# Attention output by eight full-width products over doubled values, and two blocks of weight loads asked for at other points of the sync queue, in a two-layer decoder with product-key experts

## The chip, the cores and the metric

One Trainium2 chip, eight of its cores, one launch. Each core computes the output of 32 of the 256 positions, and reads for it what it needs of the earlier ones; no core talks to another. The metric is the device time of the slowest core, in microseconds. Engines are named as the profile names them: PE (TensorE) with its weight loads PEld, DVE (VectorE), ACT (ScalarE), POOL (GpSimd), SP (SyncE), whose queue issues the weight DMAs.

## The reference, cut to what matters

Two layers. Layer 0 mixes by a gated linear recurrence (HGRN2), layer 1 by sliding-window attention whose keys and values come from the output of layer 0. Behind each mixer stand a residual and a layer norm, then a channel mixer that picks 16 experts for each of 8 heads out of 16,384 by product keys, and gathers one row of a table U and one of a table V for each expert that it picks:

```
s1, i1 = lax.top_k(s[:, :, 0], K); s2, i2 = lax.top_k(s[:, :, 1], K)      # K = 16, keys 128 + 128
top_s, j = lax.top_k(cand, K); idx = take(cidx, j); gate = softmax(top_s)
a = einsum('td,thkd->thk', x, u_tab[idx]); w = gate * gelu(a)
out = einsum('thk,thkd->td', w, v_tab[idx])
```

The attention that the change touches (W = 128, 4 key/value heads, groups of 4 query heads, head width 64):

```
q = rope(h @ w_q);  k, v = shared_kv(h0)
p = softmax(mask(q k^T * HD**-0.5) with a sink logit per head)
o = einsum('bnhgqk,bnkhd->bnqhgd', p, v);  mix = o @ w_o
h = layernorm(ALPHA * h + mix);  h = layernorm(ALPHA * h + peer(h))
```

## The kernel before, in words

All five engines run hand-written instruction lists; the order is that of the code, and semaphores tie the lists together. Each core holds 160 positions: 128 earlier ones ("a", rows of `h_a`) and its own 32 ("b"), which lie as four quarters of the width D = 1024 on 128 partitions (`h_b`).

**The weight stream.** All dense weights come as 46 units of 1 MiB (128x2048 f32) through a ring `raw` of eight places (`RING`). `load(u)` in the SP list first waits until unit u-8 has been used (`unit_done >= u - 7`), then issues the DMA. Units 28 and 29 are the shared key/value weights (`U_KV`), 30 to 33 layer 1's query projection (`U_WQ`), 34 to 37 its output projection (`U_O1`), 38 to 45 the second expert-query projection (`U_PQ1`). The SP list asks for 30 to 37 when `dots` has reached 160 (`sp.wait_ge(dots, 5 * SLOTS)`), then for a small norm table, for 38 to 41, for the second set of keys (1 MiB, `keys_t`) and for 42 to 45. By the ring, units 36 and 37 wait for the key/value units to be used, 38 to 41 for the four query units, and 42 to 45 for the four output units one by one.

**The gather phase.** The expert work goes by slots. Layer 0 has 160 of them (four units of 32 slots for the 128 earlier positions, a fifth, `u = 4`, for the core's own), layer 1 has 32. For each slot POOL issues two indirect DMAs of 512 KiB, `u_rows` and `v_rows` (`rows`, line 370), into rings of six rows each. DVE multiplies the U row with the state and sums (`dot_group`, line 1292, semaphore `dots`), ACT takes the gelu, DVE makes a diagonal weight (`weight_group`, line 1305, semaphore `weights`), and PE adds the V row (`add_row`, lines 697 and 701, semaphore `v_used`). POOL's list takes U and V gathers in turn, two slots at a time, each behind a wait for its ring place (`dots` for U, `v_used` for V). Behind slot 147 PE turns `h_a`, and computes keys and values of the 128 earlier positions into one bank (`row_unit`, line 428); ACT copies that bank to `kv_a`.

**Layer 1's attention.** Behind the last sum (slot 159) come the norm of the own positions (`norm_b`), their turning, their keys and values (line 748), the queries (`quarter_unit`, line 592), a folding product (line 755), turns (lines 758, 762), the logits (line 768), the softmax on DVE and ACT, the turning of the probabilities (lines 774, 775) and the output products (lines 786, 787). These are 16: for each of four key/value heads and each of two parities of query heads, one over the 128 earlier keys and one over the own 32, with 64 columns of values as weights and 64 strided columns of probabilities moving. An even head's output lands on partitions 0 to 63, an odd one's on 64 to 127, so that the bank is at once what the output projection needs, and one ACT copy (line 986) brings it to `aoT`. Then come the output projection (line 592 again), `norm_b`, the turning of `h_b`, and 32 products for the expert queries (line 800), whose result is all that layer 1's expert choice waits for.

Of the kernel before, what the change touches and what calls it, by code (L numbers as in the profile page):

```python
# [16 lines left out]
F32 = mybir.dt.float32  # L17
# [4 lines left out]
ACT = mybir.ActivationFunctionType  # L22
AX = mybir.AxisListType.X

P = 128
# [3 lines left out]
OWN = SEQ // CORES  # L29
WIN = P + OWN  # L30
PAST = SEQ - WIN
DC = D // P
# [6 lines left out]
QUART = D // PARTS  # L39
QH = 16  # L40
KVH = 4
GRP = QH // KVH
HD = D // QH
KV = KVH * HD
# [33 lines left out]
SLOTS = 32  # L78
GROUP = 2
NG = SLOTS // GROUP  # L80
UNITS = 6
# [3 lines left out]
ROWS = 6  # L85
MASK_UNIT = 4

CHOICE = {2: ("keys", 0), 3: ("keys", 1), 5: ("pairs", 0), 6: ("pairs", 1), 8: ("experts", 0), 10: ("experts", 1)}
LAST_PAIRS, GATES = 6, 12

PQ_ORDER = (2, 3, 0, 1, 4, 5, 6, 7)
# [19 lines left out]
def build(nc, xT, x_a, x_b, positions, first_key, stream, keys, lb, norm_w, sinks, ln, ln_b, tables_u, tables_v,  # L111
          out):
    with ExitStack() as ctx:
# [3 lines left out]
        def sem(name):  # L117
            return ctx.enter_context(nc.semaphore(name))

        def overlaid(name, *groups):  # L120
# [3 lines left out]
            def lay(stack, name, groups):  # L124
# [62 lines left out]
             ("expert", [P, UNITS, SLOTS], I32), ("dot", [P, UNITS, SLOTS], F32),  # L187
             ("gelu", [P, UNITS, SLOTS], F32), ("weight", [P, ROWS, P], F32), ("kv_a", [P, 2 * KV], F32),
             ("kT2", [P, KVH, WIN], F32), ("rt", [P, 4, KVH, HALF], F32), ("logit", [P, KVH, WIN], F32),
# [4 lines left out]
        C = overlaid(  # L194
            "queries", [("q_t", [P, NHC, WIN], F32)],
            [("kv_b", [P, 2 * KV], F32), ("kv_sum", [P, 2 * KV], F32), ("q_row", [P, QUART], F32),
             ("q4T", [P, KVH, GRP, OWN], F32), ("pT_a", [P, KVH, P], F32), ("q1_row", [P, 512], F32)])
        pT_b = sb("pT_b", [P, KVH, P])
# [5 lines left out]
        def banks(b):  # L204
# [35 lines left out]
            sem("kva_done"), sem("kva_read"), sem("kvb_copied"), sem("kvb_done"), sem("kvb_read"),  # L240
            sem("aq_read"))
        roped, a_turned, a_read = sem("roped"), sem("a_turned"), sem("a_read")
        logits, shifted, exps, probs, p_turned, p_read, a_out, a_copied = (
# [28 lines left out]
        def _(sp):  # L272
# [42 lines left out]

            sp.wait_ge(dots, 5 * SLOTS)
            for u in range(U_WQ, U_O1 + 4):
                load(u)
# [86 lines left out]
        def _(pe):  # L405
# [359 lines left out]

            pe.wait_ge(a_read, 3)
            for kv in range(KVH):
                last = pe.matmul(ps[:, 4 + kv // 2, kv % 2 * 256:kv % 2 * 256 + WIN],
                                 C.q4T[0:HD, kv].rearrange("p g t -> p (g t)"),
                                 B.kT2[0:HD, kv, :], start=True, stop=True)  # L770
# [5 lines left out]
            last.then_inc(p_turned, 1)  # L776
            pe.wait_ge(p_read, 2)
            for kv in range(KVH):
                v = slice(KV + kv * HD, KV + (kv + 1) * HD)
                for odd in range(2):  # L780
                    o = ps[odd * HD:(odd + 1) * HD, 1, 2 * kv * OWN:2 * (kv + 1) * OWN]

                    def heads(p):
                        return p.rearrange("p (a o t) -> p a o t", a=2, o=2)[:, :, odd, :]

                    pe.matmul(o, B.kv_a[:, v], heads(C.pT_a[:, kv, :]), start=True, stop=False)
                    last = pe.matmul(o, C.kv_b[0:OWN, v], heads(pT_b[0:OWN, kv, :]), start=False, stop=True)
            last.then_inc(a_out, 1)
            pe.wait_ge(a_copied, 1)
            for k in range(4):  # L790
# [31 lines left out]
        def _(act):  # L822
# [111 lines left out]
            for g in range(5 * NG):  # L934
                gelu(g)
                if g - COPY_BEHIND in QUERY_STEPS:
                    copy_queries(QUERY_STEPS[g - COPY_BEHIND])
                if g - COPY_BEHIND in SCORE_STEPS:

                    n = SCORE_STEPS[g - COPY_BEHIND]  # L940
                    if n:
                        copy_scores(n + 1, 4, n)
                    if n == 3:
                        copy_scores(4, 5, 4)
                u, i = divmod(g, NG)
                if u < A_UNITS and i == LAST_PAIRS:
                    exp_gates(u + 1)
                if g == A_UNITS * NG + MASK_UNIT:
                    root(2, 0, P)
                if g == A_UNITS * NG + 9:  # L950
                    copy_turned_a(3, 6)
                if g == A_UNITS * NG + 11:
                    act.wait_ge(kva_done, 1)
                    act.activation(B.kv_a[:], ps[:, 0, :], ACT.Copy).then_inc(kva_read, 1)

# [14 lines left out]
            act.wait_ge(kvb_done, 1)  # L970
            act.activation(C.kv_b[0:OWN, :], ps[0:OWN, 5, :], ACT.Copy).then_inc(kvb_read, 1)
            act.wait_ge(a_turned, 2)
# [12 lines left out]
            act.wait_ge(a_out, 1)  # L985
            act.activation(aoT[:].rearrange("p c t -> p (c t)"), ps[:, 1, 0:DC * OWN], ACT.Copy).then_inc(a_copied, 1)
            root(4, 1, P)
# [17 lines left out]
        def _(dve):  # L1005
# [353 lines left out]
            for b in range(2):  # L1359
# [12 lines left out]
            dve.tensor_tensor(B.prob[:], B.prob[:], B.rsum[:].unsqueeze(2).broadcast_to([P, KVH, WIN]),  # L1372
                              ALU.mult).then_inc(probs, 1)
            dve.wait_ge(unit_done, U_O1 + 4)
            norm_b(4, 3, acc_1)
# [78 lines left out]
```

## Time and profile before

| | us |
|---|---|
| runs shown: median (lowest to highest, n = 3) | 913.28 (905.95 to 918.81) |
| the profiled execution, its own time | 908.07 |
| its span on the slowest core (core 1) | 906.1 |
| spans of the eight cores | 882.7 to 906.1 |
| PE busy in the span | 583.9 |
| DVE busy | 511.3 |
| POOL busy | 390.0 |
| data moved by the core's DMA engines | 257.16 MB |

The span runs from the first to the last instruction of a core; the execution's own time has some 2 us around it. A busy time is a sum over the whole span. "GB/s" is what one core's 16 DMA engines moved.

### The profile page before, as it was taken

How to read it: one execution, taken by the hardware profiler on the slowest of the kernel's cores; microseconds unless marked ns; L12 is line 12 of the kernel's file. 1: busy time of each engine (PE TensorE's matmuls, PEld its weight loads, DVE VectorE, ACT ScalarE, POOL GpSimd, SP SyncE). 2: the span in 40 equal slices, each digit the busy share in tenths (PEclk: the TensorE clock that was granted, in tenths of full speed). 3: DMA queues.
4: the chain of work that ended last, by engine and by line, in shares of the span. 5: the costliest groups of instructions: out<-in, count | busy, mean ns of one | idle time of the engine just before them, and what ended most of it. 6: DMA issues, size and time to landing. Idle time of an engine off the chain costs nothing.

```text
span 906.1 us, 7695 instructions; the slowest of 8 cores (882.7 to 906.1 us)
## 1 busy us (share of the span) xinstructions
PE 583.9 (64%) x2640; PEld 313.3 (35%) x2640; DVE 511.3 (56%) x1318; ACT 100.1 (11%) x214; POOL 390.0 (43%) x419
## 2 busy tenths in 40 slices
PE   6996898858779786866666755664235567313233
PEld 5985894824445433422222222221002132200000
DVE  1799544786755774636775476554735421664434
ACT  2431030210100010000100001000100120100000
POOL 4080000174556563655565565456554100175540
PEclk9999899977999988979998899898558577555555
DMA  8995024699999999999999999999999999199994
GB/s 278 340 303 188 1 94 180 190 304 314 319 315 328 324 321 331 280 330 323 320 320 309 322 317 320 317 298 333 327 330 311 309 339 327 34 310 329 330 326 162
DMA packets 64613, 257.16 MB, mean 284 GB/s; under 512 B 7312, under 2 KB 7456, under 8 KB 58560
## 3 DMA queue, kind: packets, MB, share of 16 engines
q0 software_dynamic: 55648, 202.02, 69.3%
q1 hardware_dynamic: 8928, 54.66, 17.9%
q8 instruction: 21, 0.34, 0.1%
q14 instruction: 16, 0.13, 0.0%
HBM read 256.52 MB, written 0.13 MB: 283 GB/s over the span
## 4 chain that ended last, share of the span: by engine, by line
DMA 49%; PE 23%; DVE 13%; POOL 6%; issue 6%; ACT 2%; SPq 0%; POOLq 0%; DVEq 0%
DMA u_rows<-u_dram,expert 29%; DMA v_rows<-v_dram,expert 16%; PE ps L697 9%; DMA raw<-stream_dram 4%; POOL v_rows L370 3%; POOL u_rows L370 3%; PE ps L415 2%; DVE tmp L1078 2%; PE ps L428 2%; PE ps L468 1%; DVE u_rows L1292 1%; DVE decT L1077 1%; PE ps L523 1%; PE ps L592 1%; PE ps L646 1%
## 5 line engine op out<-in xcount | busy, mean ns | idle before, releaser
L1292 DVE SCALAR_TENSOR_TENSOR u_rows<-u_rows,ps 128x1024 f32<-128x1024 f32 x192 | 233.4, 1220 | 257.8 <-DMA u_rows<-u_dram,expert 255.6
L697 PE MATMUL ps<-v_rows,weight 128*128 128x512 f32 x512 | 277.1, 691 | 129.2 <-DMA v_rows<-v_dram,expert 65.3
L370 POOL DMA_INDIRECT u_rows<-u_dram,expert x192 | 181.7, 946 | 269.0 <-DVE expert L1269 188.8
L370 POOL DMA_INDIRECT v_rows<-v_dram,expert x192 | 180.0, 937 | 186.7 <-PE ps L697 133.9
L697 PEld LDWEIGHTS ps<-v_rows,weight 128*128 128x128 f32 x512 | 107.0, 220 | 292.4 <-DMA v_rows<-v_dram,expert 178.0
L701 PE MATMUL ps<-v_rows,weight 128*32 128x256 f32 x512 | 64.9, 610 | 139.4 <-DVE weight L1305 81.9
L701 PEld LDWEIGHTS ps<-v_rows,weight 128*32 128x32 f32 x512 | 13.6, 138 | 190.3 <-DMA v_rows<-v_dram,expert 178.1
L918 ACT ACTIVATE gelu<-dot 128x2 f32<-128x2 f32 x96 | 19.5, 203 | 539.9 <-DVE u_rows L1292 539.9
L415 PE MATMUL ps<-xT_t,raw 128*128 128x160 f32 (+1 forms) x288 | 42.8, 309 | 0.0
L415 PEld LDWEIGHTS ps<-xT_t,raw 128*128 128x128 f32 x288 | 41.0, 190 | 1.4 <-DMA raw<-stream_dram 0.2
L1305 DVE TENSOR_SCALAR weight<-ident,gelu,gate 128x128 f32<-128x128 f32 x128 | 39.8, 359 | 0.0
L263 POOL TENSOR_TENSOR lo<-raw,w_hi 128x2048 fp32r<-128x2048 f32 x4 | 19.0, 4759 | 37.5 <-ACT w_hi L257 37.5
L415 PEld LDWEIGHTS ps<-hT,raw 128*128 128x128 f32 x192 | 26.5, 190 | 2.8 <-issue 2.0
L415 PE MATMUL ps<-hT,raw 128*128 128x160 f32 x192 | 27.0, 300 | 0.5 <-ACT hT L886 0.5
L1208 DVE MAX8 val<-sc 128x8 f32<-128x128 f32 x24 | 5.8, 281 | 22.8 <-ACT sc L892 18.0
L646 PEld LDWEIGHTS ps<-hT,raw 128*128 128x128 f32 x128 | 16.2, 207 | 1.7 <-issue 1.0
L646 PE MATMUL ps<-hT,raw 128*128 128x128 f32 (+1 forms) x128 | 16.3, 290 | 0.6 <-ACT hT L881 0.6
L1305 DVE TENSOR_SCALAR weight<-fold,gelu,gate 128x32 f32<-128x32 f32 x64 | 16.4, 311 | 0.0
L447 PE MATMUL ps<-xT_t,raw 128*128 128x256 f32 x32 | 10.6, 504 | 8.4 <-DMA raw<-stream_dram 6.1
L1292 DVE DVE_READ_ACCUMULATOR u_rows<-u_rows,ps 128x1 f32 x192 | 15.8, 83 | 0.0
L1186 DVE SCALAR_TENSOR_TENSOR ps<-h_b,ps 128x256 f32<-128x256 f32 x4 | 1.7, 427 | 23.8 <-PE ps L592 15.4
L428 PE MATMUL ps<-raw,oT 128*128 128x512 f32 x32 | 14.0, 594 | 0.3 <-issue 0.3
(285 smaller groups left out, 612.5 us busy)
## 6 DMA issues: line engine op xcount, KB each, us to landing
raw<-stream_dram SPq DMA_DIRECT2D x45, 1024.0 KB, 12.2
u_rows<-u_dram,expert POOLq DMA_INDIRECT x192, 16.8
v_rows<-v_dram,expert POOLq DMA_INDIRECT x192, 16.6
ln_par<-ln_dram SPq DMA_DIRECT2D x4, 512.0 KB, 7.7
keys_t<-keys_dram SPq DMA_DIRECT2D x2, 1024.0 KB, 16.4
xT_t<-xT_dram SPq DMA_DIRECT2D x4, 256.0 KB, 7.6
raw<-stream_dram SPq DMA_DIRECT2D x2, 512.0 KB, 8.0
ln_par_b<-ln_b_dram SPq DMA_DIRECT2D x4, 256.0 KB, 10.4
```

The lines of the kernel that those rows point to most:

```text
L263: eng.tensor_tensor(W.lo[:, SPLIT[n] % RING, :], w, B.w_hi[:, n % HI_RING, :].bitcast(F32), ALU.subtract).then_inc(done, 1)
L370: pool.indirect_dma_start(to[:, n % ROWS, :], None, table, bass.IndirectOffsetOnAxis(ap=B.expert[:, u, k:k + 1], axis=0)).then_inc(arrived ...
L415: last = pe.matmul(dst(c), w[:, (c * DC + dc) * P:(c * DC + dc + 1) * P], act[:, dc, :], start=(dc == 0), stop=(dc == DC - 1))
L428: last = pe.matmul(dst(half), act(dc), w[:, o:o + 512], start=(dc == 0), stop=(dc == DC - 1), skip_group_check=True)
L447: last = pe.matmul(two(0, SEQ)(c), ring[:, 0, (c * DC + dc) * P:(c * DC + dc + 1) * P], B.xT_t[:, dc, :], start=(dc == 0), stop=(dc == DC ...
L646: last = pe.matmul(two(2 + k, cols.stop - cols.start)(c), w[:, (c * DC + dc) * P:(c * DC + dc + 1) * P], B.hT[:, dc, cols], start=(dc == 0 ...
L697: last = pe.matmul(acc[:, f], B.weight[:, n % ROWS, :], row[:, f], start=first, stop=end, skip_group_check=True)
L701: last = pe.matmul(acc[j * OWN:(j + 1) * OWN, 0:QUART], B.weight[:, n % ROWS, 0:OWN], row[:, j * QUART:(j + 1) * QUART], start=first, stop ...
L918: act.activation(B.gelu[:, u, k:k + GROUP], B.dot[:, u, k:k + GROUP], ACT.Gelu).then_inc(gelus, 1)
L1078: own(dve.reciprocal(B.tmp[:], dec))
L1292: dve.scalar_tensor_tensor(r, r, 1.0, h, ALU.mult, ALU.mult, accum_out=B.dot[:, u, k:k + 1]).then_inc(dots, 1)
L1305: dve.tensor_scalar(B.weight[:, n % ROWS, 0:width], eye[:], B.gelu[:, u, k:k + 1], B.gate[:, u, k:k + 1], ALU.mult, ALU.mult).then_inc(wei ...
```

## The change

Three edits. (1) The output products become eight: the values are laid down twice side by side (`v2_a`, `v2_b`, 64 + 64 columns of one head), so that one product with 128 weight columns and all 128 probability columns of a head gives the output on both halves of the partitions; the wanted half of each is then copied, even heads by ACT from partitions 0 to 63, odd heads by DVE from 64 to 127, and PE waits for both copies (`a_copied` 2). The doubling is done by ACT: where it copied 512 columns of `kv_a` once, it now copies 256 columns of keys and then 512 of doubled values out of the same bank; likewise for the own 32 rows, where the copy of the doubled values has a semaphore of its own (`vb_read`), for which PE waits ahead of the logits. (2) SP asks for units 30 to 33 when `dots` has reached 148, not 160. (3) SP asks for units 34 to 37 when `v_used` has reached 160, that is behind the last sum, not when `dots` has.

```
+WQ_AHEAD = 12
@@ sync
-            sp.wait_ge(dots, 5 * SLOTS)
-            for u in range(U_WQ, U_O1 + 4):
+            sp.wait_ge(dots, 5 * SLOTS - WQ_AHEAD)
+            for u in range(U_WQ, U_O1):
+                load(u)
+            sp.wait_ge(v_used, 5 * SLOTS)
+            for u in range(U_O1, U_O1 + 4):
                 load(u)
@@ tensor
             pe.wait_ge(a_read, 3)
+
+            pe.wait_ge(vb_read, 1)
...
             for kv in range(KVH):
-                v = slice(KV + kv * HD, KV + (kv + 1) * HD)
-                for odd in range(2):
-                    o = ps[odd * HD:(odd + 1) * HD, 1, 2 * kv * OWN:2 * (kv + 1) * OWN]
-
-                    def heads(p):
-                        return p.rearrange("p (a o t) -> p a o t", a=2, o=2)[:, :, odd, :]
-
-                    pe.matmul(o, B.kv_a[:, v], heads(C.pT_a[:, kv, :]), start=True, stop=False)
-                    last = pe.matmul(o, C.kv_b[0:OWN, v], heads(pT_b[0:OWN, kv, :]), start=False, stop=True)
+                o = ps[:, 1, kv * P:(kv + 1) * P]
+                pe.matmul(o, B.v2_a[:, kv, :], C.pT_a[:, kv, :], start=True, stop=False, skip_group_check=True)
+                last = pe.matmul(o, C.v2_b[0:OWN, kv, :], pT_b[0:OWN, kv, :], start=False, stop=True,
+                                 skip_group_check=True)
             last.then_inc(a_out, 1)
-            pe.wait_ge(a_copied, 1)
+            pe.wait_ge(a_copied, 2)
@@ scalar
-                    act.activation(B.kv_a[:], ps[:, 0, :], ACT.Copy).then_inc(kva_read, 1)
+                    act.activation(B.kv_a[:], ps[:, 0, 0:KV], ACT.Copy).then_inc(kva_read, 1)
+                    act.activation(B.v2_a[:].rearrange("p h (s d) -> p h s d", s=2),
+                                   ps[:, 0, KV:].rearrange("p (h d) -> p h d", h=KVH).unsqueeze(2).broadcast_to(
+                                       [P, KVH, 2, HD]), ACT.Copy).then_inc(kva_read, 1)
...
-            act.activation(C.kv_b[0:OWN, :], ps[0:OWN, 5, :], ACT.Copy).then_inc(kvb_read, 1)
+            act.activation(C.kv_b[0:OWN, :], ps[0:OWN, 5, 0:KV], ACT.Copy).then_inc(kvb_read, 1)
+            act.activation(C.v2_b[0:OWN].rearrange("p h (s d) -> p h s d", s=2),
+                           ps[0:OWN, 5, KV:].rearrange("p (h d) -> p h d", h=KVH).unsqueeze(2).broadcast_to(
+                               [OWN, KVH, 2, HD]), ACT.Copy).then_inc(vb_read, 1)
...
-            act.activation(aoT[:].rearrange("p c t -> p (c t)"), ps[:, 1, 0:DC * OWN], ACT.Copy).then_inc(a_copied, 1)
+            act.activation(aoT[0:HD], ps[0:HD, 1, :].rearrange("p (c o t) -> p c o t", c=DC, o=2)[:, :, 0, :],
+                           ACT.Copy).then_inc(a_copied, 1)
@@ vector
+            dve.wait_ge(a_out, 1)
+            dve.tensor_copy(aoT[HD:], ps[HD:, 1, :].rearrange("p (c o t) -> p c o t", c=DC, o=2)[:, :, 1, :]).then_inc(
+                a_copied, 1)
```

The SP list from the last table of layer 0 on, before (`raw` is the ring of weight units, `x7` the number of equal issues in a row):

```order
14 L285 DMA ln_par_b<-ln_b_dram 128x512
15 L277 DMA raw<-stream_dram 128x2048 [waits unit_done] x2
16 L277 DMA raw<-stream_dram 128x2048 [waits unit_done,dots]
17 L277 DMA raw<-stream_dram 128x2048 [waits unit_done] x7
18 L285 DMA ln_par_b<-ln_b_dram 128x512 [waits row_ready]
19 L277 DMA raw<-stream_dram 128x2048 [waits unit_done] x4
20 L325 DMA keys_t<-keys_dram 128x2048 [waits sc_ready]
```

The same stretch of the SP list, changed:

```order
15 L280 DMA raw<-stream_dram 128x2048 [waits unit_done] x2
16 L280 DMA raw<-stream_dram 128x2048 [waits unit_done,dots]
17 L280 DMA raw<-stream_dram 128x2048 [waits unit_done] x3
18 L280 DMA raw<-stream_dram 128x2048 [waits unit_done,v_used]
19 L280 DMA raw<-stream_dram 128x2048 [waits unit_done] x3
20 L288 DMA ln_par_b<-ln_b_dram 128x512 [waits row_ready]
21 L280 DMA raw<-stream_dram 128x2048 [waits unit_done] x4
22 L331 DMA keys_t<-keys_dram 128x2048 [waits sc_ready]
```

The order of the transfers stays; the block of eight is cut into two blocks of four, each behind a wait of its own.

The PE list at the output products of the attention, before (two of the eight pairs of rows; the other six read alike):

```order
251 L775 MATMUL ps<-ident,prob 32x128
252 L786 MATMUL ps<-pT_a,kv_a 64x64
253 L787 MATMUL ps<-pT_b,kv_b 64x64
254 L786 MATMUL ps<-pT_a,kv_a 64x64
255 L787 MATMUL ps<-pT_b,kv_b 64x64
```

And changed (the doubled values read `v_a` and `v_b` here; L598 is the output projection):

```order
251 L783 MATMUL ps<-ident,prob 32x128
252 L789 MATMUL ps<-pT_a,v_a 128x128
253 L790 MATMUL ps<-pT_b,v_b 128x128
254 L789 MATMUL ps<-pT_a,v_a 128x128
255 L790 MATMUL ps<-pT_b,v_b 128x128
256 L789 MATMUL ps<-pT_a,v_a 128x128
257 L790 MATMUL ps<-pT_b,v_b 128x128
258 L789 MATMUL ps<-pT_a,v_a 128x128
259 L790 MATMUL ps<-pT_b,v_b 128x128
260 L598 MATMUL ps<-raw,aoT 32x256 x32
```

Sixteen products with a 64x64 result have become eight with a 128x128 one, at the same place between the turned probabilities and the output projection.

## Rows read from the trace of the kernel before

**Rows 1.** Page, the span in 40 slices: DMA busy tenths, and GB/s.
```profile
DMA  8995024699999999999999999999999999199994
GB/s 278 340 303 188 1 94 180 190 304 314 319 315 328 324 321 331 280 330 323 320 320 309 322 317 320 317 298 333 327 330 311 309 339 327 34 310 329 330 326 162
```
**Rows 2.** Page, the chain that ended last: shares by engine and by line.
```profile
DMA 49%; PE 23%; DVE 13%; POOL 6%; issue 6%; ACT 2%; SPq 0%; POOLq 0%; DVEq 0%
DMA u_rows<-u_dram,expert 29%; DMA v_rows<-v_dram,expert 16%; PE ps L697 9%; DMA raw<-stream_dram 4%; POOL v_rows L370 3%; POOL u_rows L370 3%; PE ps L415 2%; DVE tmp L1078 2%; PE ps L428 2%; PE ps L468 1%; DVE u_rows L1292 1%; DVE decT L1077 1%; PE ps L523 1%; PE ps L592 1%; PE ps L646 1%
```
**Rows 3.** Windows: stretch, its us, engines' busy us, PEclk, DMA share, GB/s.
```profile
186.00:342.00 156.00, 122.49 (x393) 65.11 (x394) 101.66 (x281) 14.62 (x39) 90.66 (x97) 0.88 0.99 319
676.00:690.00 14.00, 6.64 (x41) 2.73 (x42) 5.17 (x11) 1.20 (x3) 7.54 (x8) 0.56 0.99 327
696.00:700.00 4.00, 2.65 (x34) 0.83 (x32) 1.28 (x5) 0.69 (x2) 1.88 (x3) 1.00 0.63 227
713.00:715.00 2.00, 1.81 (x16) 0.43 (x16) 0.66 (x4) 1.35 (x2) 0.00 (x0) 0.50 0.56 178
719.00:755.00 36.00, 24.40 (x206) 13.40 (x206) 7.14 (x32) 9.36 (x22) 0.00 (x0) 0.67 1.00 341
```
**Rows 4.** Timeline of SP's queue, core 1: the weight units' issues from 342 us on.
```profile
342.00 1.11 SPq L277 DMA_DIRECT2D raw<-stream_dram  x2
...
712.86 14.65 SPq L277 DMA_DIRECT2D raw<-stream_dram  x8
...
728.12 2.47 SPq L277 DMA_DIRECT2D raw<-stream_dram  x4
...
752.21 3.56 SPq L277 DMA_DIRECT2D raw<-stream_dram  x4
```
**Rows 5.** Windows of line 1292 alone: DVE busy (instructions), PEclk, DMA share, GB/s.
```profile
329.00:363.90 34.90, 11.06 (x18) 0.76 0.99 329
...
363.90:712.90 349.00, 129.79 (x212) 0.82 0.99 317
```
**Rows 6.** Timeline of DVE: the dots of slots 147 and 159.
```profile
674.62 1.22 DVE L1292 SCALAR_TENSOR_TENSOR u_rows<-u_rows,ps 128x1024 f32<-128x1024 f32 x1
...
711.60 1.22 DVE L1292 SCALAR_TENSOR_TENSOR u_rows<-u_rows,ps 128x1024 f32<-128x1024 f32 x1 [0.63 <-DMA u_rows<-u_dram,expert]
```
**Rows 7.** Timeline: POOL behind the key/value products, the last sum, the queries' products.
```profile
697.58 0.94 POOL L370 DMA_INDIRECT v_rows<-v_dram,expert  x1 [5.91 <-PE ps L701]
...
716.78 1.08 PE L701 MATMUL ps<-v_rows,weight 128*32 128x256 f32 x8 [0.21 <-DMA v_rows<-v_dram,expert]
...
726.45 3.76 PE L592 MATMUL ps<-raw,hT 128*32 128x256 f32 x64
```
**Rows 8.** Output products: timeline, windows, and weight loads by form (count, busy, mean ns).
```profile
743.22 0.48 PE L786 MATMUL ps<-pT_a,kv_a 128*64 128x64 f32 x2 [1.16 <-ACT pT_b L984]
...
749.78 0.38 ACT L986 ACTIVATE aoT<-ps 128x256 f32<-128x256 f32 x1 [6.62 <-PE ps L787]
...
743.00:749.00 6.00, 5.78 (x29) 4.14 (x30) 0.00 (x0) 0.17 (x1) 0.00 (x0) 0.50 1.00 350
...
94.00:97.00 3.00, 3.00 (x14) 3.00 (x15) 1.14 (x2) 0.00 (x0) 0.00 (x0) 0.50 0.00 0
...
L774 PEld LDWEIGHTS ps<-ident,prob 128*128 128x128 f32 x4 | 0.9, 218 | 5.9 <-DVE prob L1372 5.7
```
**Rows 9.** Timeline of PE, core 1: the products of layer 1's expert queries.
```profile
760.55 7.67 PE L800 MATMUL ps<-raw,hT 128*32 128x512 f32 x56 [0.47 <-ACT hT L886]
...
770.54 1.93 PE L800 MATMUL ps<-raw,hT 128*32 128x512 f32 x8 [2.32 <-DMA raw<-stream_dram]
```
**Rows 10.** The same of core 3, with its last four issues.
```profile
747.49 3.62 SPq L277 DMA_DIRECT2D raw<-stream_dram  x4
...
755.88 7.70 PE L800 MATMUL ps<-raw,hT 128*32 128x512 f32 x56 [0.47 <-ACT hT L886]
764.24 1.06 PE L800 MATMUL ps<-raw,hT 128*32 128x512 f32 x8 [0.66 <-DMA raw<-stream_dram]
```

More of the change, by code:

```diff
@@ L187, in build @@
              ("expert", [P, UNITS, SLOTS], I32), ("dot", [P, UNITS, SLOTS], F32),
-             ("gelu", [P, UNITS, SLOTS], F32), ("weight", [P, ROWS, P], F32), ("kv_a", [P, 2 * KV], F32),
+             ("gelu", [P, UNITS, SLOTS], F32), ("weight", [P, ROWS, P], F32), ("kv_a", [P, KV], F32),
+             ("v2_a", [P, KVH, 2 * HD], F32),
              ("kT2", [P, KVH, WIN], F32), ("rt", [P, 4, KVH, HALF], F32), ("logit", [P, KVH, WIN], F32),
@@ L195, in build @@
             "queries", [("q_t", [P, NHC, WIN], F32)],
-            [("kv_b", [P, 2 * KV], F32), ("kv_sum", [P, 2 * KV], F32), ("q_row", [P, QUART], F32),
+            [("kv_b", [P, KV], F32), ("v2_b", [P, KVH, 2 * HD], F32), ("kv_sum", [P, 2 * KV], F32), ("q_row", [P, QUART], F32),
              ("q4T", [P, KVH, GRP, OWN], F32), ("pT_a", [P, KVH, P], F32), ("q1_row", [P, 512], F32)])
@@ L241, in build @@
             sem("aq_read"))
+        vb_read = sem("vb_read")
         roped, a_turned, a_read = sem("roped"), sem("a_turned"), sem("a_read")
```

## The prediction

> **What bounds the kernel now.** I read the slices first, then the shares of the chain that ended last, then windows over the stretches that the change touches, and last the timeline between the end of layer 0's gathers and the expert choice of layer 1. In the slices the reader is to see that the DMA engines are full from slice 8 to slice 33, in both the gather phase and the attention behind it [rows 1]; the chain spends 49% of the span in DMA, 45% of it in gathers [rows 2]. From 186 to 342 us their share is 0.99 at 319 GB/s, and from 719 to 755 us, where no gather is left, 1.00 at 341 GB/s, with weight units alone [rows 3]. So no part of this stretch has free bandwidth, except two holes: 696 to 700 us at a share of 0.63, when PE was held by the key/value products and POOL stood for 5.91 us [rows 3, 7], and 713 to 715 us at 0.56, between the last gathers and the first units of the eight [rows 3, 4].
>
> Two chains run from the last sum (its row starts at 716.78 and ends at 717.86 [rows 7]) to the end of the expert queries' products at 770.54 + 1.93 = 772.47 [rows 9], 54.6 us. PE's: norm, keys and values, queries, attention, output projection, norm, products. SP's: bytes through a full queue. On core 1 the data came last (PE stood 2.32 us for it), on core 3 the last wait is only 0.66 us [rows 9, 10]. They are nearly even, and a gain on one alone is cut short by the other.
>
> **Part 1, the query units twelve slots sooner.** Slot 147's dot ends at 675.84, slot 159's at 712.82 [rows 6], so the issue moves from 712.86 [rows 4] to some 675.9. PE needs these units at 726.45 [rows 7], and they are not late there now; being sooner gains nothing at that point. Their bytes go where the queue is full: 4 x 1.05 = 4.19 MB between slots 147 and 159, from 676 to 690 us at a share of 0.99 and 327 GB/s [rows 3]. Two prices. By the rate of a full queue (4.19 MB at 341 GB/s) 12.3 us. By the kernel's own precedent: at 342.00 two units are loaded amid gathers [rows 4]; from 329.0 to 363.9 the 18 instructions of line 1292 are 9 slots in 34.9 us, while behind it 106 slots take 349.0 us, 3.29 each [rows 5]. Nine slots at that pace are 29.6, so 2.1 MB cost 5.3 us, and four units 10.6 us. Set against the first price is the hole at 696 us, up to 4 x 0.37 = 1.5 us of which the new bytes can fill: 12.3 - 1.5 = 10.8. I take 10.8 us for how much later the last sum ends. The other ends: 0, if the gathers had slack that the share of 0.99 hides, and 12.3 + 5.9, if the key/value products leave a hole of their own length again. The first block of ACT copies, now 256 + 512 columns where 512 stood, adds under half a microsecond to one gelu (the own copy of 256 columns takes 0.38 [rows 8]) and hides behind the gathers' wait; without that cover it costs those 0.4 us.
>
> **Part 2, the output units behind the last sum.** Before, eight units were asked for at 712.86, but their traffic began about 715 [rows 3, 4], so only about 1 MB moved ahead of the last sum. It didn't hold up the last V rows: the last wait for one is 0.21 us [rows 7]. So the later issue frees nothing, and opens a hole: from the last gathers to about 2 us behind the last sum the queue runs dry. The hole costs nothing to PE by itself, since the output units are wanted 32 us later.
>
> **Part 3, the eight products.** Before, from 743.22 to the copy's start at 749.78 are 6.56 us [rows 8]; the window within has 29 matmul records in 5.78 busy us at a granted clock of 0.50 (1.2 GHz), 0.20 us each, and a product is two records, so 32 in all. After, 16 records of 128x128. The nearest row is that of attention-like products of that size at the same clock: 14 records in 3.00 us, 0.214 each, with PEld busy for all 3.00 [rows 8]. 16 x 0.214 + 0.2 for the tail = 3.6 us: 2.9 less. The other end: weight loads of 128 columns that nothing hides, 0.218 each [rows 8]: 16 x 0.432 = 6.9, 0.3 more than before. I take the row that shows the operation. ACT's copy has the same 256 columns on half the partitions, 0.38, and DVE's runs beside it; DVE stood idle there and nothing is queued behind its wait but the norm that waits for the output projection anyway. The new wait for `vb_read` lies ahead of the logits, behind an ACT copy of at most 0.6 us that ends before the turned queries arrive: nothing.
>
> One rule speaks against this part. The Trainium skill (TensorE: Matmul & The Clock Gate, "The mechanism") says that a weight load overlaps a running matmul only when the two use different row groups of the array. Products over all 128 rows would then pay load and matmul in turn, and by that rule the part gives nothing. The row of 14 records in 3.00 us, beside 3.00 us of loads, doesn't agree with it.
>
> **The stretch behind the last sum, put together.** PE's chain: from 717.86 to the first output unit's use, where SP issues at 752.21 [rows 4, 7], 34.35 us, less 2.9 = 31.45. From there to the end of the products without waits, core 3: 764.24 + 1.06 - 747.49 - 0.66 = 17.15 [rows 10]. Sum 48.6 us. DMA's chain, counted from the last sum: 2 us to start; two output units (2.1 MB, 6.2 us) to 8.2; the next two wait for the key/value products (done when the queries start at 726.45 [rows 7], so 8.6) and start at 10.6; these, four units, the keys and a norm table are 7.6 MB, 22.2 us at 341 GB/s, to 32.8; the last four start 2 us behind 31.45, at 33.5, and take 12.3: 45.8, and 1.1 to 1.9 for the last unit's products, at most 47.7. PE's chain ends last, at 48.6. Against 54.6 now, 6.0 us are given back.
>
> **The sum.** +10.8 - 6.0 = +4.8 us. Layer 1's own gathers are untouched. The profiled execution's span goes from 906.1 to 910.9, its own time from 908.07 to 912.9. That execution lies 5.2 under the median shown, and the four executions together have a mean of 911.5; I put the change on that: 916.3 us.
>
> **Rivals.**
> - *Free bandwidth after all.* The gathers are held by their ring of six rows and their latency, not by bytes, and the units ride beside them. For it: the queue moves 341 GB/s with units alone and 319 with gathers alone [rows 3], so it may have some more to give. Against it: the 5.3 us that two units cost. Then the last sum moves by 1 to 2 us and 6.0 are given back: -4.5, 907 us.
> - *Bytes for bytes.* The queue stays full, the holes filled equal the new ones, and the end of the weight stream stays: 0 to +1, 912 us. For it: the same bytes before and after. Against: at least 2 + 2.4 + 0.7 us of new holes in the account above, beside 1.5 filled.
> - *The loads of 128 weight columns stand in the open.* The output products take 6.9 us; PE's chain is 51.8, only 2.8 come back: +8.0, 919.5 us. This is what the skill's rule would make of it. Against it the 0.214 us row.
> - *A second dry queue, the slower side.* POOL issues in order, U behind V. With units ahead of them V rows land later, PE comes to the key/value products later, and their hold on POOL, 5.91 us [rows 7], falls behind the units' landing: the queue empties as now, and once more while POOL catches up. 12.3 + 5.9 = 18.2, nothing filled; and nothing is given back if the output units, asked for so late, meet the last sum's stragglers and reach PE last: +18, 930 us. It decides from about 4 us of share under 0.5 within slots 148 to 159.
>
> **How the numbers follow.** The forecast 0.53, free bandwidth 0.17, bytes for bytes 0.18, loads in the open 0.07, dry queue 0.05. The range reaches from the free-bandwidth case's 907, with a microsecond for the scatter of the runs, to the 919.5 of the open loads with the 5 to 6 us by which the shown runs lie above their median: 906 to 925. By over 2%, 18 us and about what a measurement of this kernel can tell from no change, slower only the dry queue and a bad median come (0.04); faster by as much nothing in the profile allows (0.02); within 2% 0.94.
>
> **What would show it.** Right: query units issued at about 676; the last sum 8 to 13 us later than 717.9; 16 records at the output products in some 3.6 us; products of the expert queries that end 48 to 50 us behind the last sum with little wait for data. A last sum at 720 or earlier proves part 1 wrong; 6 us at the output products part 3; a stretch of 52 us or more behind the last sum the account of the given-back time.

## The result, and the profile after

The changed kernel takes 918.23 us (median of 10 runs, 914.57 to 927.89), the kernel before 907.71 us (median of 10, 902.09 to 919.27): ratio 1.0137, 95% interval 1.0086 to 1.0187. By the ratio that is 12.4 us slower (the two medians differ by 10.5), where 4.8 were forecast. It lies within 2%, and within the stated range; the interval leaves out "no change". In some runs the cores of one die show a lower granted clock and take longer: ratios leave such runs out, medians and ranges keep them, and of all_behind_last_sum, whose profile shows the second die so, cores 0 to 3 alone are read.

The page's slices of the profiled execution (its own time 921.27 us, span 919.3 on core 5; 40 slices of 23 us), and the chain's shares:

```profile
DMA  8995035687999999999999999999999588199993
GB/s 277 341 284 189 1 101 166 202 276 227 327 328 317 302 321 316 348 333 326 329 312 333 318 330 328 333 332 331 324 330 333 208 274 321 36 318 314 324 331 145
DMA 40%; PE 26%; DVE 11%; issue 10%; POOL 9%; ACT 2%; another core or an unknown queue 1%; SPq 0%; POOLq 0%; DVEq 0%
```

Where before all slices from 8 (counted from 0) up to the wait at the expert choice were full [rows 1], slice 31 now falls to 5 tenths and 208 GB/s, and DMA's share of the chain from 49% to 40% [rows 2]. The windows of core 5 say where that is (columns as in [rows 3]; the busy times are those of PE, PEld, DVE, ACT and POOL):

```profile
680.00:720.00 40.00, 20.22 (x104) 7.00 (x99) 12.21 (x30) 2.60 (x7) 14.64 (x16) 0.63 0.98 336
724.00:733.00 9.00, 5.63 (x48) 1.36 (x44) 3.60 (x9) 1.49 (x2) 0.00 (x0) 0.53 0.13 49
738.00:775.00 37.00, 25.33 (x188) 13.16 (x188) 8.08 (x34) 8.69 (x21) 0.00 (x0) 0.64 0.79 275
```

With the units among the gathers the queue is full as before. Around the last sum it is dry for nine microseconds (share 0.13), and behind it no longer full: 0.79, where 719 to 755 us stood at 1.00 [rows 3]. The timelines of SP, DVE and PE on core 5 answer to [rows 4, 6, 7, 9]. A row of a timeline gives start and duration in us, engine, line, operation, what it writes and reads, shapes and count, and in brackets the engine's idle time before it with what ended that:

```profile
679.51 63.04 SPq L280 DMA_DIRECT2D raw<-stream_dram  x8
...
767.27 2.04 SPq L280 DMA_DIRECT2D raw<-stream_dram  x2
```
```profile
678.26 1.22 DVE L1303 SCALAR_TENSOR_TENSOR u_rows<-u_rows,ps 128x1024 f32<-128x1024 f32 x1 [0.90 <-DMA u_rows<-u_dram,expert]
...
726.47 1.22 DVE L1303 SCALAR_TENSOR_TENSOR u_rows<-u_rows,ps 128x1024 f32<-128x1024 f32 x1
```
```profile
731.55 1.08 PE L707 MATMUL ps<-v_rows,weight 128*32 128x256 f32 x8 [0.17 <-DMA v_rows<-v_dram,expert]
...
776.70 8.83 PE L804 MATMUL ps<-raw,hT 128*32 128x512 f32 x64 [0.47 <-ACT hT L890]
```

The query units are asked for at 679.51, right behind slot 147's dot (679.48). From there to slot 159's dot (727.69) are 48.2 us, where before it was 675.84 to 712.82 [rows 6], 37.0. On this core the expert queries' products no longer wait for data: PE sets the stretch. Windows of core 1 before, and then of core 5 of the changed kernel, each from slot 147's dot to slot 159's and from there to the last sum, show that the new bytes pass ahead of the last dot and that the queue then has next to nothing left:

```profile
675.84:712.82 36.98, 19.39 (x120) 7.15 (x120) 17.97 (x45) 2.62 (x8) 16.05 (x17) 0.68 0.95 312
712.82:717.86 5.04, 4.26 (x33) 0.91 (x34) 0.84 (x6) 1.49 (x2) 0.00 (x0) 0.50 0.82 270
```
```profile
679.48:727.69 48.21, 22.43 (x120) 7.62 (x120) 17.98 (x44) 3.00 (x9) 16.03 (x17) 0.61 0.91 315
727.69:732.63 4.94, 4.21 (x33) 0.91 (x34) 0.84 (x5) 1.49 (x2) 0.00 (x0) 0.51 0.07 22
```

The output products:

```profile
758.91 0.50 PEld L789 LDWEIGHTS ps<-pT_a,v_a 128*128 128x128 f32 x2 [1.64 <-ACT pT_b L994]
758.91 0.79 PE L789 MATMUL ps<-pT_a,v_a 128*128 128x128 f32 x2 [1.15 <-ACT pT_b L994]
759.63 0.50 PEld L790 LDWEIGHTS ps<-pT_b,v_b 32*128 32x128 f32 x2 [0.22 <-issue]
759.63 0.79 PE L790 MATMUL ps<-pT_b,v_b 32*128 32x128 f32 x2
...
765.28 3.21 PE L598 MATMUL ps<-raw,aoT 128*32 128x256 f32 x28 [0.52 <-DVE aoT L1386]
```

A product over 128 rows and the one over 32 rows behind it follow each other at 0.72 us, 0.36 for each of their two records, not the 0.214 of the row that the prediction took. In the gap between the products PEld shows an idle 0.22.

One span says little here: cores of one run differ by 12 to 23 us. So all that follows is read as a median over the eight cores of a profile, worked out from each core's timeline: from the end of slot 147's dot to that of slot 159's ("twelve slots"), to the end of the last sum, the output products from their first start to the output projection's first ("products with copy"), and from the last sum to the end of the expert queries' products ("behind the last sum"), with the wait for units in those products. Ratios are against before, with 95% interval. Seven of the profiles (before, p3_eight_products, p3_grouped, eight_grouped, sixteen_grouped, keys_last, sixteen_keys_last) have the sync queue of before up to the last sum, and their stretches to it read 41.7 to 43.5 us: so much a number of that column can move by itself. Where the queue is called idle for some us, that is a stretch's time less its DMA share of it, again as a median over the cores.

| kernel | ratio | twelve slots | to the last sum | products with copy | behind the last sum | wait |
|---|---|---|---|---|---|---|
| before | 1 | 36.7 | 41.9 | 7.00 | 53.9 | 1.0 |
| changed | 1.0137 (1.0086 to 1.0187) | 50.3 | 55.1 | 6.38 | 52.9 | 0.0 |
| p1_units_sooner | 1.0114 (1.0087 to 1.0140) | 50.8 | 55.6 | 7.00 | 53.5 | 0.2 |
| p2_output_late | 0.9999 (0.9979 to 1.0020) | 36.8 | 42.4 | 7.00 | 53.4 | 0.1 |
| p3_eight_products | 1.0025 (1.0001 to 1.0049) | 36.5 | 43.0 | 6.38 | 52.9 | 0.0 |
| p3_grouped | 0.9987 (0.9970 to 1.0004) | 36.4 | 43.5 | 4.60 | 51.6 | 1.4 |
| half_units_sooner | 1.0065 (1.0039 to 1.0091) | 42.0 | 48.4 | 7.00 | 53.3 | 0.0 |
| units_36_sooner | 1.0115 (1.0084 to 1.0145) | 35.7 | 43.6 | 7.00 | 52.9 | 0.0 |
| eight_grouped | 0.9985 (0.9966 to 1.0003) | 37.1 | 43.5 | 4.59 | 52.8 | 2.1 |
| sixteen_grouped | 0.9991 (0.9966 to 1.0015) | 36.9 | 41.9 | 2.65 | 52.5 | 2.8 |
| changed_queue_sixteen | 1.0051 (1.0022 to 1.0080) | 49.8 | 54.6 | 2.65 | 49.2 | 0.3 |
| all_behind_last_sum, cores 0 to 3 | 1.0028 (0.9991 to 1.0064) | 37.0 | 42.4 | 7.00 | 57.7 | 1.0 |
| keys_last | 1.0010 (0.9974 to 1.0046) | 36.2 | 43.1 | 7.00 | 52.9 | 0.0 |
| sixteen_keys_last | 0.9958 (0.9924 to 0.9992) | 36.3 | 41.7 | 2.65 | 50.3 | 1.0 |

### The profile page after: what moved, and what is told of

It reads as the page before. It is cut to its first block, busy times and chain, and to the rows that moved or that the text cites. A ratio compares the mean times of both kernels' runs of the same rounds, so it can differ in the third digit from the quotient of the medians.

```text
span 919.3 us, 7668 instructions; the slowest of 8 cores (907.6 to 919.3 us)
## 1 busy us (share of the span) xinstructions
PE 594.1 (65%) x2624; PEld 315.9 (34%) x2624; DVE 509.8 (55%) x1319; ACT 100.2 (11%) x216; POOL 390.1 (42%) x419
## 4 chain that ended last, share of the span: by engine, by line
DMA 40%; PE 26%; DVE 11%; issue 10%; POOL 9%; ACT 2%; another core or an unknown queue 1%; SPq 0%; POOLq 0%; DVEq 0%
DMA u_rows<-u_dram,expert 23%; DMA v_rows<-v_dram,expert 16%; PE ps L703 10%; POOL u_rows L376 4%; POOL v_rows L376 4%; PE ps L421 3%; DMA raw<-stream_dram 2%; DVE tmp L1089 2%; PE ps L434 2%; PE ps L474 1%; PE ps L652 1%; PE ps L598 1%; DVE decT L1088 1%; PE ps L529 1%
## 5 line engine op out<-in xcount | busy, mean ns | idle before, releaser
L703 PE MATMUL ps<-v_rows,weight 128*128 128x512 f32 x512 | 282.9, 703 | 104.7 <-DVE weight L1316 38.3
L703 PEld LDWEIGHTS ps<-v_rows,weight 128*128 128x128 f32 x512 | 109.0, 224 | 272.2 <-issue 201.2
L688 PE MATMUL ps<-keys_t,q_t 128*128 128x128 f32 x24 | 6.9, 376 | 14.9 <-issue 14.9
L453 PE MATMUL ps<-xT_t,raw 128*128 128x256 f32 x32 | 10.5, 493 | 6.9 <-DMA raw<-stream_dram 6.6
## 6 DMA issues: line engine op xcount, KB each, us to landing
ln_par_b<-ln_b_dram SPq DMA_DIRECT2D x4, 256.0 KB, 10.4
```

The lines of the kernel that those rows point to most:

```text
L453: last = pe.matmul(two(0, SEQ)(c), ring[:, 0, (c * DC + dc) * P:(c * DC + dc + 1) * P], B.xT_t[:, dc, :], start=(dc == 0), stop=(dc == DC ...
L703: last = pe.matmul(acc[:, f], B.weight[:, n % ROWS, :], row[:, f], start=first, stop=end, skip_group_check=True)
```

## Experiments: the three parts alone

**p1_units_sooner**: the query units at dots 148, all else as before.

```
-            sp.wait_ge(dots, 5 * SLOTS)
-            for u in range(U_WQ, U_O1 + 4):
+            sp.wait_ge(dots, 5 * SLOTS - 12)
+            for u in range(U_WQ, U_O1):
+                load(u)
+            sp.wait_ge(dots, 5 * SLOTS)
+            for u in range(U_O1, U_O1 + 4):
```

> The kernel before with the four query units asked for at dots 148, the four output units at dots 160 as before. Bytes theory (the units' 4.19 MB go through a full queue ahead of the last dots, at the gathers' rate): from dot 148 to dot 160 some 13 us more than before's 36.7 (median of the cores), 50 us, and since little of it comes back behind the last sum, the kernel is 11 to 13 us slower, ratio 1.012 to 1.014. Dry-queue theory (what costs is that the output units start behind the last sum, so that the queue stands empty around it): at most 3 us slower, ratio under 1.004, and the 8 us of dry queue around the last sum are gone.

The twelve slots take 14.1 us more, and the ratio is 1.0114: the bytes theory holds, and nearly all of the change's loss is in this part. The dry queue did not go, though: the ring lets only two output units in ahead of the key/value products, and from slot 147's dot to the last sum the queue is idle for 4.4 us (median of the cores; before 2.8, changed 7.3), and for another 7.7 from there to the output products (before 0, changed 5.2).

**p2_output_late**: only the output units moved, behind the last sum.

```
-            sp.wait_ge(dots, 5 * SLOTS)
-            for u in range(U_WQ, U_O1 + 4):
+            sp.wait_ge(dots, 5 * SLOTS - 0)
+            for u in range(U_WQ, U_O1):
+                load(u)
+            sp.wait_ge(v_used, 5 * SLOTS)
+            for u in range(U_O1, U_O1 + 4):
```

> The kernel before with the query units asked for at dots 160 as before, the output units only behind the last sum. Bytes theory: dots and last sum stay where they are (36.7 us for the 12 slots, 5 to 6 us from dot 160 to the last sum), the stretch behind the last sum stays at 53 to 55 us: within 2 us of before. Dry-queue theory: 6 to 10 us slower.

No difference (0.9999): the late output units cost nothing by themselves. This run does not test the dry queue, since the query units fill the queue here (idle for 3.3 us from slot 147's dot to the last sum, and not at all from there to the output products). Against a price of the dry queue speaks the changed kernel beside p1_units_sooner: 2.9 us more of idle queue ahead of the last sum, but 55.1 us to it against 55.6, and 52.9 behind it against 53.5. The dry queue is what is left once the units have been paid for elsewhere.

**p3_eight_products**: the products, copies and doubled values of the change, the sync queue as before.

> The kernel before with the eight products over doubled values alone. The output products with their copy take 6.4 us instead of 7.0, as in the changed kernel. Where the stretch behind the last sum is set by the full queue nothing comes of it; if PE sets it 0.6 us: ratio 0.998 to 1.001. Both theories of the sync queue say the same here.

Products with copy 6.38 us, as in the changed kernel, 0.6 less than before. The ratio of 1.0025 lies just above 1, and above the expected 1.001; 43.0 us to the last sum is within what the kernels with this queue show, and eight_grouped, with the same copies, has 0.9985. I take it for no difference.

## Experiments: does the price follow the bytes?

**half_units_sooner**: two of the four units at dots 148, the other two at 160.

> The kernel before with two of the four query units asked for at dots 148, the other two and the output units at dots 160. Bytes theory: half of what four units cost (13.7 to 14.2 us in the stretch from dot 148 to dot 160), 43 to 44 us instead of 36.7; and 5 to 6 us slower in all, ratio 1.005 to 1.007. Rival (any units among the last slots break the gathers' rhythm once, whatever their number): 48 to 51 us and a ratio of 1.010 or more.

The stretch to the last sum takes 6.5 us more, half of the 13.7 of four units; the ratio is 1.0065, against 1.0114. The twelve slots alone are 42.0, a microsecond less than expected, and the rest of it shows between the last dot and the last sum.

**units_36_sooner**: `sp.wait_ge(dots, 5 * SLOTS - 36)` for the four units.

> The query units asked for at dots 124, 36 slots ahead, the output units at dots 160. Bytes theory: the place doesn't matter, the bytes do: from dot 124 to dot 160 some 13 to 14 us more than before's 113.6, the last twelve slots at before's 36 to 38 us, ratio 1.010 to 1.014. Rival (it costs because it falls on the last slots, where POOL's list runs out and nothing catches up): the gathers catch up over 36 slots, 5 us or less, ratio under 1.006.

The twelve last slots are as before, and the price has moved: from slot 123's dot to the last sum are 133.2 us against 119.4, 13.8 more, of which 10.5 fall before the last dot. The ratio, 1.0115, is that of twelve slots ahead. It is the bytes and not the place: 4.19 MB at the 319 GB/s of the gather phase [rows 3] are 13.1 us.

**all_behind_last_sum**: the other direction, all eight units at `v_used` 160.

> The kernel before with all eight units asked for behind the last sum. Nothing is taken from the gathers, dots and last sum stay. The query units, wanted 8.9 us behind the last sum, come at 2 us + 4.2 MB at 341 GB/s, 14 us: PE waits 3 to 5 us for units there, the stretch behind the last sum is 56 to 59 us, ratio 1.003 to 1.005. Rival (the last gathers, free of 1 MB of units, end sooner and pay for it): same as before, 0.999 to 1.001.

Its ratio doesn't tell the two apart. The stretch behind the last sum is 57.7 us, with 3.1 us of waiting for the query and key/value stage's units (median of the four) and dots where they were: the mechanism of the expectation, while the gathers gained nothing from 1 MB less (42.4 us to the last sum). By the profile nothing is won by asking later; that it costs time, the ratio leaves open.

## Experiments: what a product costs

**p3_grouped**: the eight products, first the four over the earlier keys, then the four over the own rows. Each of the first four has a start flag of its own, and with them in this order the output leaves out part of the sums over the earlier keys; eight_grouped below has the full sums.

```
             for kv in range(KVH):
-                o = ps[:, 1, kv * P:(kv + 1) * P]
-                pe.matmul(o, B.v2_a[:, kv, :], C.pT_a[:, kv, :], start=True, stop=False, skip_group_check=True)
-                last = pe.matmul(o, C.v2_b[0:OWN, kv, :], pT_b[0:OWN, kv, :], start=False, stop=True,
+                pe.matmul(ps[:, 1, kv * P:(kv + 1) * P], B.v2_a[:, kv, :], C.pT_a[:, kv, :], start=True, stop=False,
+                          skip_group_check=True)
+            for kv in range(KVH):
+                last = pe.matmul(ps[:, 1, kv * P:(kv + 1) * P], C.v2_b[0:OWN, kv, :], pT_b[0:OWN, kv, :],
```

> The eight products in another order: the four over the 128 earlier keys first, then the four over the own 32. Theory of alternation (a load of 128 weight columns hides beside a running product when the one before it used the same rows, as at the attention of layer 0 with 0.23 us a record, and doesn't between products over 128 and over 32 rows): 16 records at 0.21 to 0.24, 3.5 to 3.9 us, the products with their copy 4.0 to 4.4 us. Rival (accumulation into the same columns, or the doubled values as weights, cost the same wherever they stand): 0.36 a record as now, 6.4 us with the copy. Time: ratio 0.996 to 1.001 by either, since the full queue cuts the gain short.

The timeline and a window of it (granted clock 0.50, as in the changed kernel's products at 759 to 764 us):

```profile
742.61 2.07 PE L784 MATMUL ps<-pT_a,v_a 128*128 128x128 f32 x8 [1.15 <-ACT pT_b L991]
744.61 1.78 PEld L787 LDWEIGHTS ps<-pT_b,v_b 32*128 32x128 f32 x8 [0.22 <-issue]
744.61 2.07 PE L787 MATMUL ps<-pT_b,v_b 32*128 32x128 f32 x8
...
742.60:746.60 4.00, 3.99 (x16) 3.56 (x16) 0.00 (x0) 0.00 (x0) 0.00 (x0) 0.50 0.97 330
```

Sixteen records in 4.0 us, 0.25 each with the step between the groups, 1.8 us less than in the alternating order; with the copy 4.60, a little over the expected 4.0 to 4.4. The products, their sizes and the clock are the same; the order alone differs. PEld's idle 0.22, which came at every product in the alternating order, comes once here, at the step from 128 rows to 32.

The order changes a second thing: in turns, each product adds to the columns that the one ahead has just written. The kernel before has a row that tells the two apart, layer 0's first expert queries on core 1, where eight products in a row, all over 128 rows, add to the same 128 columns:

```profile
166.09 3.74 PE L646 MATMUL ps<-hT,raw 128*128 128x128 f32 x32
...
166.09:169.79 3.70, 3.70 (x34) 3.55 (x32) 2.94 (x18) 0.38 (x1) 0.00 (x0) 1.00 0.96 224
```

They take 0.116 us a record at a granted clock of 1.00, by proportion 0.23 at 0.50, with PEld busy beside PE. Adding to the same columns is thus not what costs 0.36. What is left is the change of rows, where the idle 0.22 stands.

**sixteen_grouped**: the kernel before, its sixteen products in two groups, one start flag for each half of the partitions.

```
-            for kv in range(KVH):
-                v = slice(KV + kv * HD, KV + (kv + 1) * HD)
-                for odd in range(2):
+            for own_rows in range(2):
+                for kv in range(KVH):
+                    v = slice(KV + kv * HD, KV + (kv + 1) * HD)
+                    for odd in range(2):
...
+                            pe.matmul(o, B.kv_a[:, v], heads(C.pT_a[:, kv, :]), start=(kv == 0), stop=False,
```

> The kernel before with nothing changed but the order of its sixteen products: the eight over the earlier keys first, then the eight over the own rows. Alternation theory: a record of 64 columns goes from 0.20 to 0.12 to 0.15 us when its weight load hides, the products with their copy take 4.4 to 5.3 us instead of 7.0, without any doubled values. Rival (0.20 is the floor of such a short product): 7.0 stay.

```profile
745.71 1.12 PE L791 MATMUL ps<-pT_a,kv_a 128*64 128x64 f32 x16 [1.15 <-ACT pT_b L989]
746.76 1.12 PE L788 MATMUL ps<-pT_b,kv_b 32*64 32x64 f32 x16
747.93 0.38 ACT L991 ACTIVATE aoT<-ps 128x256 f32<-128x256 f32 x1 [2.27 <-PE ps L788]
```

Sixteen records in 1.05 us, 0.066 each, at a granted clock of 0.50. The expectation was well off (2.65 us with copy, not 4.4 to 5.3), on the good side: the doubled values weren't needed. The time hardly followed (0.9991): PE now waits 2.8 us for units, and of the 4.4 us only 1.4 are left in the stretch behind the last sum.

**eight_grouped**: p3_grouped with `start=(kv == 0)`.

> The sync queue as before and the eight products in two groups, over the earlier keys and then over the own rows, with one start flag for the bank. The products with their copy 4.6 us instead of 7.0 (16 records at 0.235, as measured in that order). PE reaches the output units 2.4 us sooner, and the queue of weight units then ends last on most cores, so at most 1 to 2 us come of it: ratio 0.997 to 1.000. Rival (PE alone sets the stretch behind the last sum): 2.4 us, 0.9974 and waits for data at the expert queries' products that stay at about 1 us.

4.59 us with copy, 2.1 us of waiting for units, ratio 0.9985 (0.9966 to 1.0003). The wait doubled, so the queue cuts the gain short; how much came through the interval doesn't say.

## Experiments: the two limits behind the last sum

**changed_queue_sixteen**: the changed kernel's sync queue with the grouped sixteen products.

> The changed kernel's sync queue (query units at dots 148, output units behind the last sum) with the sixteen products in two groups, 2.65 us with their copy as measured in that order, where the changed kernel took 6.4. In the changed kernel PE never waits for units behind the last sum, so if PE sets that stretch, what PE gains comes back in full: the stretch goes from 52.9 to some 49 to 50 us, and the kernel is 8 to 9 us slower than before, ratio 1.009 to 1.010 (changed: 1.014). Rival (the queue, dry around the last sum, is a limit of its own just behind PE's): the stretch stays above 51.5 us with waits for units of 2 us or more, ratio 1.012 or more.

The stretch behind the last sum is 49.2 us with waits of 0.3: 3.7 us less than in the changed kernel, whose products took 3.7 more. Here a gain of PE comes back in full, but the 12.7 us ahead of the last sum stay, and the kernel is slower than before (1.0051, where 1.009 to 1.010 were expected). The profile's own sum, +12.7 - 4.7 = +8.0 us, would be 1.0088 and lies above the interval's 1.0080: medians over the cores of one profile are not the time of the slowest core.

**keys_last** and **sixteen_keys_last**: layer 1's keys (1 MiB) behind the last four units, without and with the grouped products.

```
-            sp.wait_ge(sc_ready, 4)
-            sp.dma_start(B.keys_t[:], keys[1]).then_inc(keys_in, 16)
             for u in range(U_PQ1 + 4, N_UNITS):
                 load(u)
+            sp.wait_ge(sc_ready, 4)
+            sp.dma_start(B.keys_t[:], keys[1]).then_inc(keys_in, 16)
```

> The kernel before with layer 1's keys asked for behind the last four units, not ahead of them. Where the queue ends last (four or five of eight cores, waits of 1 to 2.5 us for the last unit) the last unit comes up to 3 us sooner: the waits at the expert queries' products go to 0, the stretch behind the last sum from 53.9 to 53 us, ratio 0.998 to 1.000. Rival (the keys then come late): the scores' products wait for them and nothing or less than nothing is won.

> Both: sixteen products in two groups, keys behind the last units. In the grouped kernel PE waited 2.75 us for units at the expert queries' products (median of the cores); with 3.1 us of keys behind them that wait goes, and the 4.35 us that PE gained come through for the most part: stretch behind the last sum 50 us, ratio 0.995 to 0.997. Rival (full queue with the same bytes, the wait only moves to the keys): 52.5 us from the last sum to the products' end or the same time in a wait for the keys, ratio 0.998 or more.

Alone, the keys' move takes the wait away (1.0 to 0.0) and changes no time, as the median core's wait was small. With both, the wait is 1.0 us, where sixteen_grouped had 2.8, the stretch 50.3, where it had 52.5, and the kernel 0.9958 (0.9924 to 0.9992), by the ratio 3.8 us faster than before. It is the one version here whose interval lies below 1. That interval overlaps the one of sixteen_grouped (0.9966 to 1.0015), so the keys' share in it is seen in the profile only.

## Why the prediction was right or wrong

**Sign and size.** A small loss within 2% was forecast; it came, 2.6 times as large. The mechanism named for the loss (bytes moved into a full queue) is shown by three doses: none, two units and four units give 0, 6.5 and 13.7 us to the last sum. Two terms of the sum were off, part 1 by 2.4 us and the given-back time by 5.0.

**Part 1, 10.8 us: mis-sized.** It measured 13.2 in the changed kernel and 13.7 alone. Two steps were too kind. The first price took 341 GB/s, the rate of the units by themselves; they travel among gathers, at 319, which makes 13.1. And 1.5 us were taken off for the hole at 696 us [rows 3]. The new bytes did fill it, but in the changed kernel the queue runs dry a few us ahead of the last dot instead: over the twelve slots it is idle for 2.9 us, where before it was for 2.4, so nothing was saved. The second price, 5.3 us for two units, was read from one place of nine slots; two units measured 6.5.

**Part 2, nothing: right.** p2_output_late, 0.9999.

**Part 3, 2.9 us: failed.** "I take the row that shows the operation": it showed products of the right size and clock, but each over the same 128 rows as the one ahead. The change alternates products over 128 rows with products over 32, and there a record takes 0.36, not 0.214. 0.6 us came.

The rule that stood against this part (the Trainium skill, TensorE: Matmul & The Clock Gate, "The mechanism": a weight load overlaps a running matmul only when the two use different row groups) had led to a price of 6.9 us, nearer to the measured 5.8 than mine was. The runs agree with it in one half only. In the changed kernel's order, where the 32 rows lie within the 128, the load at each change stands in the open (idle 0.22). With equal rows throughout a group, where by that rule nothing would hide, the loads hide: 0.25 a record in p3_grouped, PEld busy for 3.56 of 4.00 us beside PE.

**Given back, 6.0 us: the largest miss, 1.0 came.** The forecast put 31.45 us from the last sum to the first output unit's use and 17.15 from there, 48.6 in all. The changed kernel's medians are 34.65 and 18.25, 52.9 in all. Of the first 3.2 us, 2.3 are part 3's; 0.9 are the starting point, for core 1, with 34.35 us before, is among the quick ones (median 35.65). 0.7 more are that core 1's stretch of 54.6 us stood for the kernel, whose median is 53.9, with a wait of 1.0 and not 2.32. The last 1.1 us lie behind the output products, and 1.0 of them can be placed: from the output projection's start to the expert queries' first product the changed kernel takes 11.4 us, the kernel before 10.4. In it the granted clock rose later. In that stretch it is 0.65 on seven of the changed kernel's cores, and 0.82 or 0.83 on seven cores before, whose eighth has 0.65 and 11.4 us too. The first microseconds of it, on core 5 of the changed kernel and on core 1 before:

```profile
765.00:771.00 6.00, 5.72 (x64) 2.71 (x64) 0.23 (x1) 1.46 (x2) 0.00 (x0) 0.58 0.42 124
```
```profile
750.00:756.00 6.00, 5.16 (x64) 2.39 (x64) 0.52 (x2) 1.45 (x2) 0.00 (x0) 0.72 1.00 366
```

p3_eight_products has 11.4 us there as well, and 0.64 or 0.65 on five of its cores; p1_units_sooner has 10.6 and no such core. So the later rise goes with the eight products in turns and not with the queue, and it takes back what they had won. It isn't theirs alone, for three cores each of half_units_sooner and sixteen_grouped show it too, and its cause is open.

That the stretch is then PE's, with the queue a little behind, held: no wait on seven of the changed kernel's cores, and changed_queue_sixteen gives back what PE gains.

**Rivals.** Free bandwidth and bytes for bytes both fell with the doses. The second dry queue fell too: the queue did run dry, at the end of the slots and around the last sum, but the last sum came 13.2 us later and not 18, and the output units did not reach PE late. By the prediction's own signs its account of the given-back time is wrong (52.9 us, and 52 was the mark), and part 3 with it: 16 records took 5.8 us, not some 3.6. Open loads came nearest in time (+8.0 us), and a load does stand in the open at each change of rows, but most of the 12.4 us is the bytes' and the missing give-back's.

## What to carry to other kernels

Before a load is moved earlier, look at which limit the two places have. Here it went from a stretch that PE bounds, though the queue is full there too, into one that DMA bounds, and every byte was paid at the gathers' rate; asking for it 12 or 36 slots ahead made no difference. And price a matmul by a row with the same neighbours, not only the same size and clock.

## What the runs showed of the hardware

Two things I hadn't expected. f32 products over 128 rows and over 32 rows in turn take 0.36 us a record (128 weight columns, 128 moving) at a granted clock of 0.50, and in groups of like rows 0.25. And f32 products of 64 weight columns that go to the two halves of the columns in turn take 0.066 us a record in groups of like rows, a third of the 0.20 that they take when rows alternate, and under a third of the 0.214 of a 128-column record, where half the columns alone would make half. That neighbours on different halves run beside each other would explain it, but isn't shown: the grouped order changed both which rows and which half neighbouring products use, and no run tells the two apart.
